# Scores of two heads on 64 partitions each, and softmax loops that step by pairs of units

**Profiler page.** How to read it: one execution, slowest core, us unless ns; L and a number is a source line. 1 busy time by engine, 2 the same in 40 slices (tenths; PEclk the granted TensorE clock), 3 DMA queues, 4 the chain that set the end, 5 groups by cost and what they waited for, 6 DMA issues and landing times. The chain is left out here.

```text
span 2887.7 us, 43155 instructions
## 1 busy us (share of the span) xinstructions
PE 2637.8 (91%) x17316; PEld 1394.6 (48%) x17316; DVE 1088.9 (38%) x2320; ACT 708.5 (25%) x1851; POOL 219.1 (8%) x256
## 2 busy tenths in 40 slices
PE   7999999999999889998799999988899969999997
PEld 3564644665646567655344444435565543322322
DVE  3022440213345665457321212246652552223324
ACT  2134321333322244332111212112342320000000
POOL 1100200000101001012000000001100010000000
PEclk9999999999999999998899999998999969999999
DMA  7243615443614001115899999971102239999995
GB/s 223 82 131 102 172 49 139 110 132 88 157 52 111 1 7 38 65 56 213 321 390 395 401 396 399 384 228 37 28 1 95 95 146 394 407 404 409 410 410 219
DMA packets 268621, 569.96 MB, mean 197 GB/s; under 512 B 12416, under 2 KB 203200, under 8 KB 219328
## 3 DMA queue, kind: packets, MB, share of 16 engines
q1 hardware_dynamic: 256512, 528.69, 50.1%
q0 software_dynamic: 11824, 39.18, 5.1%
q10 hardware_dynamic: 144, 0.14, 0.0%
HBM read 551.53 MB, written 16.42 MB: 197 GB/s over the span
## 5 line engine op out<-in xcount | busy, mean ns | idle before, releaser
L460 PE MATMUL ps<-turned,ring 128*128 128x512 f32 (+1 forms) x1408 | 552.5, 553 | 10.3 <-ACT turned L1594 8.8
L460 PEld LDWEIGHTS ps<-turned,ring 128*128 128x128 f32 x1408 | 270.7, 194 | 280.7 <-issue 260.4
L705 PE MATMUL ps<-ring,mixT 128*128 128x512 f32 x512 | 224.2, 597 | 0.8 <-DVE mixT L1775 0.8
L1249 ACT ACTIVATE work<-ps 128x512 f32<-128x512 f32 x32 | 19.1, 598 | 695.0 <-PE ps L1153 414.7
L506 PE MATMUL ps<-kz,qz 96*128 96x256 f32 (+3 forms) x384 | 166.3, 520 | 24.6 <-DVE qz L2197 8.8
L705 PEld LDWEIGHTS ps<-ring,mixT 128*128 128x128 f32 x512 | 97.0, 192 | 118.8 <-issue 117.4
L1803 ACT ACTIVATE probs_v<-ps,col 128x256 f32<-128x256 f32 (+5 forms) x216 | 136.4, 631 | 72.9 <-DVE col L1753 37.7
L1816 ACT ACTIVATE probsT<-ps 128x512 f32<-128x512 f32 (+3 forms) x280 | 120.1, 455 | 136.0 <-PE ps L546 106.8
L1749 DVE TENSOR_REDUCE col<-ps 128x1 f32<-128x256 f32 (+4 forms) x136 | 78.8, 579 | 176.0 <-PE ps L506 169.7
L471 PE MATMUL ps<-ring,turned 128*128 128x128 f32 x1216 | 140.4, 278 | 4.5 <-ACT turned L1594 4.5
L532 PE MATMUL ps<-const,probs_v 128*128 128x128 f32 x752 | 125.6, 284 | 20.2 <-DVE probs_v L1767 18.1
(11 more groups left out here) (299 smaller groups left out, 3581.1 us busy)
## 6 DMA issues: line engine op xcount, KB each, us to landing
ring<-in_w_gate SPq DMA_DIRECT2D x64, 1024.0 KB
mixT<-in_w_up SPq DMA_DIRECT2D x64, 1024.0 KB, 14.9
ring<-in_w_mod SPq DMA_DIRECT2D x96, 512.0 KB, 4.0
ring<-in_w_up SPq DMA_DIRECT2D x48, 1024.0 KB
ring<-in_w_in SPq DMA_DIRECT2D x82, 512.0 KB, 7.3
turned<-in_w_gate SPq DMA_DIRECT2D x32, 1024.0 KB, 19.3
mixcT<-in_w_down SPq DMA_DIRECT2D x32, 1024.0 KB
probs_v<-in_w_down SPq DMA_DIRECT2D x32, 1024.0 KB
```

Source lines behind the costliest of these rows:

```text
L460: mm = nc.tensor.matmul(ps[:, b, 0:n], w[:, k, :], rhs[:, k, 0:n], start=(k == 0), stop=(k == KD - 1))
L705: mm = nc.tensor.matmul(ps[:, b, :], lhs[:, k, tl * P:(tl + 1) * P], w, start=(k == 0), stop=(k == KD - 1))
```

**Timings so far.**

| what | value |
|---|---|
| time, median of 3 runs | 2884.62 us (2878.33 to 2889.76) |
| the profiled execution, its time | 2889.52 us |
| the profiled execution, its span | 2887.7 us |
| TensorE busy, matmuls | 2637.8 us (91%) |
| TensorE busy, weight loads | 1394.6 us (48%) |
| VectorE busy | 1088.9 us (38%) |
| ScalarE busy | 708.5 us (25%) |
| GpSimd busy | 219.1 us (8%) |
| memory read | 551.53 MB |

**Reference program.**

```
# memory (first block): 4 heads of 64, 512 queries, 256 keys
mem_p = softmax(einsum('bhsd,bhmd->bhsm', mq, mk) * head_scale)
out_mem = einsum('bhsm,bhmd->bhsd', mem_p, mv)

# windowed (second block): 8 query heads over 2 key heads, blocks of 128 queries
s_win = where(valid, einsum('bqhgd,bkhd->bhgqk', qb, kb) * scale, NEG_INF)
s_ctx = einsum('bqhgd,bkhd->bhgqk', qb, kc) * scale          # 256 context keys
p = softmax(concatenate([s_win, s_ctx, s_sink], -1))
out = p[..., :span] @ vb + p[..., span:span + 256] @ vc

# neighbourhood (second block): 4 heads, bias by relative position
s_nb = where(mask, einsum('bqhd,bkhd->bhqk', qr, kr) * scale + bias, NEG_INF)
p = softmax(concatenate([s_nb, s_ctx], -1))

# layer 0 only: the 256 context rows attend to themselves, with the same heads
```

**Modification.** Heads are kept two to a slot: head 2c on partitions 0 to 63 and head 2c + 1 on partitions 64 to 127, which is how the projections leave them. So one instruction evacuates a projection, the rotation writes queries in one instruction, the single windowed key heads are written to both halves, and the zeroing of spare partitions is gone. Scores of two heads are issued alternately on the two halves of the partitions. The loops of all three engines for the memory, windowed, neighbourhood and context units step by pairs: TensorE issues two scores, then the turns of the pair before and its value matmuls; VectorE takes two maxima, then two divisions; ScalarE copies unit i - 2 and then takes the exponential of unit i. The forgetting and latent heads keep the loops and the layout of before.

```diff
+        def by_rows(ph):
+            return ph[0] not in ("fox", "mla")
+
+        def pe_scores_pair(pe, pair):
+            (kind, l, part), t, hh = pair[0]
+            c = hh // 2
+            for u in pair:
+                w = before(u, score_span)
+                if w is not None:
+                    pe.wait_ge(*at("probs", w))
+            q = (QC if kind in ("ca", "cb") else qz)[:, c, t * P:(t + 1) * P]
...
+            elif kind == "nb":
+                parts = [(kz[:, c, :], 0), (KC[:, 2 + c, :], SEQ)]
             else:
                 j0, j1 = max(t - 1, 0), min(t + 1, NT - 1)
                 w = (j1 - j0 + 1) * P
...
+                parts = [(kz[:, part, j0 * P:(j1 + 1) * P], 0)]
+                if w == 2 * P:
+                    parts.append((KC[:, part, :], w))
+                else:
+                    parts += [(KC[:, part, i * P:(i + 1) * P], w + i * P) for i in range(NC)]
+                masked = [(before16, 0)] * (t > 0) + [(causal16, w - P)] * (t < NT - 1)
+            for n, (keys, o) in enumerate(parts):
+                for e, u in enumerate(pair):
+                    R = slice(e * HD, (e + 1) * HD)
+                    mm = nc.tensor.matmul(s_psum(u)[:, o:o + keys.shape[-1]], q[R, :], keys[R, :], start=True, stop=True,
+                                          skip_group_check=True)
...
+        def pe_softmax_pairs(pe, ph):
+            us = joined(ph)
+            for i in range(0, len(us) + 2, 2):
+                if i < len(us):
+                    pe_scores_pair(pe, us[i:i + 2])
+                if i > 0:
+                    for u in us[i - 2:i]:
+                        pe_turn(pe, u)
+                    pe_pv(pe, us[i - 1])
...
-            pe.wait_ge(*at("zero_rows", ("mem", l)))
...
-                pe.wait_ge(*at("zero_rows", ("second", l)))
...
+            if by_rows(ph):
+                for i in range(0, len(us) + 2, 2):
+                    for step in (top, norm):
+                        for u in us[i:i + 2]:
+                            step(u)
+                    for n in range(i, min(i + 2, len(us))):
+                        if between:
+                            between(n)
+                    if i > 0:
+                        leave(us[i - 1])
...
+            if by_rows(ph):
+                for i in range(len(us) + 2):
+                    if i >= 2:
+                        copy(us[i - 2])
+                    if i < len(us):
+                        expo(us[i])
...
+            if not apart:
+                nc.scalar.activation(dst[:, c % 2, 0:n], ps[:, bank_of(job), 0:n], ACT.Copy,
+                                     scale=scale).then_inc(*done("evac_act", job))
+                return
...
-            dst = qz if name == "aq" else kz
-            for e in range(2):
-                R = slice(e * HD, (e + 1) * HD)
-                ins = nc.vector.tensor_tensor(dst[0:HD, 2 * (c % 2) + e, :], rt1[R, :], rot_t[R, :], ALU.add)
+            if name == "aq":
+                ins = nc.vector.tensor_tensor(qz[:, c % 2, :], rt1, rot_t[:, :], ALU.add)
+            else:
+
+                for part in range(2):
+                    R = slice(part * HD, (part + 1) * HD)
+                    for e in range(2):
+                        ins = nc.vector.tensor_tensor(kz[e * HD:(e + 1) * HD, part, :], rt1[R, :], rot_t[R, :], ALU.add)
...
-                nc.gpsimd.memset(qz[HR, :, :], 0.0)
-                nc.gpsimd.memset(kz[HR, :, :], 0.0).then_inc(*done("zero_rows", ("mem", l)))
...
-                nc.gpsimd.memset(QC[HR, :, :], 0.0)
-                nc.gpsimd.memset(KC[HR, :, :], 0.0)
-                nc.gpsimd.memset(qz[HR, :, :], 0.0)
-                nc.gpsimd.memset(kz[HR, :, :], 0.0).then_inc(*done("zero_rows", ("second", l)))
```

More of the change, by code:

```diff
@@ L483, in pe_scores @@
             S = s_psum(u)
[L484 to L503, removed]
+            q = qz[0:KROWS, hh, t * P:(t + 1) * P]
+            parts = [(q, kz[0:KROWS, hh, 0:(t + 1) * P], 0), (unit16, causal16, t * P)]
             for lhs, rhs, o in parts:
@@ L508, in pe_scores @@
             mm.then_inc(*done("scores", u))
+        def by_rows(ph):
[8 more added lines that the diff above has]
+            q = (QC if kind in ("ca", "cb") else qz)[:, c, t * P:(t + 1) * P]
+            masked = []
+            if kind == "mem":
+                parts = [(kz[:, c, 0:CTX], 0)]
+            elif kind == "ca":
+                parts = [(KC[:, part, :], 0)]
+            elif kind == "cb":
+                parts = [(KC[:, 2 + c, :], 0)]
+            elif kind == "nb":
+                parts = [(kz[:, c, :], 0), (KC[:, 2 + c, :], SEQ)]
+            else:
+                j0, j1 = max(t - 1, 0), min(t + 1, NT - 1)
+                w = (j1 - j0 + 1) * P
+                parts = [(kz[:, part, j0 * P:(j1 + 1) * P], 0)]
[9 more added lines that the diff above has]
+                                          skip_group_check=True)
+                    if n == len(parts) - 1 and not masked:
+                        mm.then_inc(*done("scores", u))
+            for u in pair * bool(masked):
+                for mask, o in masked:
+                    mm = nc.tensor.matmul(s_psum(u)[:, o:o + P], unit16, mask, start=False, stop=True,
+                                          skip_group_check=True)
+                mm.then_inc(*done("scores", u))
         def v_block(u, j):
@@ L548, in pe_pv @@
             mm.then_inc(*done("job_done", job))
+        def pe_softmax_pairs(pe, ph):
[7 more added lines that the diff above has]
+                    pe_pv(pe, us[i - 1])
+                for n in (i, i + 1):
+                    if mods_at(ph, n, 0):
+                        pe_mod(pe, mods_at(ph, n, 0))
+                    if mods_at(ph, n, 2):
+                        pe_mod_turn(pe, mods_at(ph, n, 2))
         def pe_softmax(pe, ph):
+            if by_rows(ph):
+                return pe_softmax_pairs(pe, ph)
             us = joined(ph)
@@ L1778, in leave @@
                 ins.then_inc(*done("evac_dve", job))
+            if by_rows(ph):
[8 more added lines that the diff above has]
+                        leave(us[i - 1])
+                    for n in (i, i + 1):
+                        if mods_at(ph, n, 3):
+                            dve_mod(dve, mods_at(ph, n, 3))
+                return
             lag = lag_of(ph)
@@ L1818, in copy @@
                                          ACT.Copy).then_inc(*done("probsT_ready", (u, c)))
+            if by_rows(ph):
+                for i in range(len(us) + 2):
[3 more added lines that the diff above has]
+                        expo(us[i])
+                    if mods_at(ph, i, 1):
+                        act_mod(act, mods_at(ph, i, 1))
+                return
             lag = lag_of(ph)
@@ L1827, in act_softmax, with act_heads @@
                     act_mod(act, mods_at(ph, i, 1))
-        def act_heads(act, name, l, c, r, dst, scale=1.0, heads=True):
+        def act_heads(act, name, l, c, r, dst, scale=1.0):
+            apart = name in ("fq", "fk", "sq", "sk")
             job = (name, l, c, r) if r is not None else (name, l, c)
@@ L2216, in act_second_block @@
             for c in range(2):
-                act_ctx_keys(act, l, ("bk", l, c, 1), 2 + 2 * c)
+                act_ctx_keys(act, l, ("bk", l, c, 1), 2 + c)
             for c in range(2):
@@ L2292, in act_ctx_keys @@
             act.wait_ge(*at("job_done", job))
-            for e in range(2):
-                ins = nc.scalar.activation(KC[0:HD, first + e, :], ps[e * HD:(e + 1) * HD, bank_of(job), 0:CTX], ACT.Copy)
+            if job[0] == "bk":
+                ins = nc.scalar.activation(KC[:, first, :], ps[:, bank_of(job), 0:CTX], ACT.Copy)
+            else:
+                for part in range(2):
+                    for e in range(2):
+                        ins = nc.scalar.activation(KC[e * HD:(e + 1) * HD, part, :],
+                                                   ps[part * HD:(part + 1) * HD, bank_of(job), 0:CTX], ACT.Copy)
             ins.then_inc(*done("evac_act", job))
@@ L2528, in _ @@
                     pool.wait_ge(sem("bias_landed"), 32 * (HEADS * l + hh + 1))
-                    pool.wait_ge(*at("zero_rows", ("second", l)))
                     rows14 = b[:, 64:960].rearrange("p (s k) -> p s k", k=64)
```

**Outcome.** Slower: a run takes 1.5% more time than it did.

The time went from 2883.79 us to 2924.24 us, medians of four runs each (2919.09 to 2938.59 after). The ratio is 1.0149, with a 95% interval of 1.0125 to 1.0173: the change made the kernel slower by 1.5%.

The account below looks back on a forecast made before the run. TensorE was taken to bound the attention loops before, with an added wait making each pair's chain longer; +6 neighbourhood, +17 windowed, +3 memory and context, about 5 given back, sum +21, gave 2906 us, range 2850 to 2936.

Parts of the forecast that it names:

- TensorE bounds the loops of before, and scores side by side halve that part of its work: Second-block and memory attention loops: two heads' scores run side by side, halving about 1.5 us per neighbourhood unit, 1.2 per windowed.
- What is added is a chain: Neighbourhood pairs: old value matmuls wait for the new pair's maximum; about 6.7 us against 6.34, +6 us over 16 pairs.
- The windowed pairs: Windowed heads, no bias add but a sink step: estimated 5.7 us a pair against 5.18, +17 us over 32 pairs.
- Memory and context pairs: The 28 memory and context pairs together were put at +3 us.
- Fewer evacuations, the undivided rotation and the missing zeroing: Fewer evacuations, queries rotated undivided and no zeroing were estimated to give back about 5 us.
- The sum, +21 us, reaches the end: The expert stage starts when attention ends, so the whole +21 us reaches the end: 2906 us.
- The strongest way to the other side: Old pair's turns and value matmuls hide the chain: some 73 us saved, about 2812 us; faster was given 0.21.

**Why the direction was right and the size too small.**

The main cause: the loops by pairs keep only one pair of heads in flight, so each pair's chain through TensorE, VectorE and ScalarE sets the time, and TensorE waits for it. On the kernel before, these loops alone, with the old layout and undivided scores, made the time 2986.3 us against 2881.5, a ratio of 1.034 (1.028 to 1.041). In the six attention stages of the second block (two windowed parts and the neighbourhood heads, in each of two layers) they raised TensorE's idle time from 30 to 93 us; a further 36 us there are the same matmuls at a lower granted clock, mostly in two stages (0.72 and 0.65), so not all of the loss is the chain. The scores side by side shorten that chain, from 7.03 to 5.94 us in a windowed pair and from 7.45 to 6.68 in a neighbourhood pair, and with the rest of the layout they bring the time back to 2924.2 us. That is still over the loop of before, in which TensorE was the bound with 5.05 and 6.34 us. With the whole change TensorE's idle time in the six stages is 123 us, its busy time 57 us less than before.

- **TensorE bounds the loops of before, and scores side by side halve that part of its work.** Right, or nearly: before, TensorE was idle for 30 of the 323 us of the six stages. Four matmuls of 512 columns on the two halves take 1.13 us, as two did before, and TensorE's busy time fell by 72 us, 57 of them in the six attention stages of the second block. The Trainium skill, TensorEngine Tiling (Array Packing), section Tiling Modes, says that different tiles can load weights and multiply in parallel; the trace agrees, with those 1.13 us.
- **What is added is a chain: the value matmuls of the old pair wait for a copy that ScalarE makes only after the new pair's first exponential.** Right, link by link, in the neighbourhood heads: scores 1.60, maximum 1.72, exponential 0.89, copies 1.01, value matmuls 1.46, together 6.68 us, where 6.7 had been worked out (6.55 from rows, the rest allowed for hand-overs). The value matmuls' wait for copies rose from 6.6 to 81.3 us over the six stages. The neighbourhood stages, in layer 0 with four context pairs, grew by 3.8 and 1.7 us, 5.5 us together; 6 had been forecast.
- **The windowed pairs were put at 5.7 us against 5.18, +17 us.** This is the term that was mis-sized: the windowed stages, with their context units in layer 0, grew by 30.0 us (12.7, 7.3, 5.6 and 4.4). The forecast was +0.52 us a pair. The 5.18 us were those of a pair of the last tile in the first part of layer 0, and that same pair took 6.29 us after the change, +1.11. Inner tiles at full clock in layer 1 went from 5.05 to 5.94 us, +0.89. The estimate had no row for the links of a windowed pair: scores 1.62, maximum 1.20, exponential 0.96 (with the sum's read-out and the sink), copies 0.91, value matmuls 1.25. And in the first part of layer 0 VectorE makes convolution taps, 1.67 us per pair while they last, which before stood in two pieces and now stand as one between the divisions and the next maximum: the maximum starts 2.32 us after the scores, where it is 1.62 without taps, and an inner pair takes 6.52 us, where it took 5.45. That stage also ran at a lower clock (0.86 against 0.91), with one inner pair of 7.70 us at the lower level. In the first part of layer 1 a VectorE addition of 128x1 took 2.06 us instead of 0.16 while GpSimd ran an addition of 2.08 us, and the pair took 7.05 us. No run took the taps, the clock and this addition apart.
- **Memory and context pairs at +3 us.** Too low: the two memory stages alone grew by 2.7 and 3.5 us, 6.1 together; the context pairs lie inside the stages of layer 0 and were not separated. Their scores have four buffers, but the loop by pairs gives up the lag of three units there too. With pairs of scores in the old order of the loops the memory took 26.0 and 23.2 us, less than the 26.7 and 24.6 before.
- **Fewer evacuations, the undivided rotation and the missing zeroing give back 5 us.** The stretches between the stages got shorter by 9.6 us up to the end of attention. Of that, 4.7 us lie in the latent attention of layer 1, whose loop is the same in both kernels: it took 29.95 us at a granted clock of 0.77 before and 25.25 us at 0.93 after, which nothing in the forecast had foreseen. What is left is 4.9 us. The estimate had no row behind it, so that it fits is partly luck; which of the three gave how much was not taken apart.
- **The sum, +21 us, reaches the end.** It reaches it: the stretch with the expert stage of layer 0, from one layer's attention to the next, took 815.4 us before and 815.2 after. The sum itself was too small: +35.5 in the six stages, +6.1 in the memory, -9.6 between them, -2.4 behind, 29.6 us between the two traces, and 40 us between the medians. The difference between these two is where the profiled executions lay, 5.7 us above the median before and 5.2 us below it after; of the -9.6, the 4.7 us in the latent attention are clock, which was not forecast.
- **The strongest way to the other side, that turns and value matmuls hide the chain and some 73 us are gained.** It did not happen, since the value matmuls are themselves a link of the chain. With both of ScalarE's copies moved ahead of both exponentials the time fell to 2913.7 us, no further: the wait moved to the scores, which fill both wide buffers and so wait for the second exponential.

A rival was that the layout itself costs: the layout with the old loops took 2986.7 us, and scores on 64 instead of 96 partitions alone 2962.8 us. In both TensorE is busy at a lower clock (113 and 130 us at the lower level of 1.2 GHz in the six stages, idle for 23 and 20 us), while in the changed kernel it is idle for 123 us at the clock of before (47 us at the lower level, against 46). So that cost is real where scores of one head stand alone, and it isn't what the changed kernel pays. What it does pay of it is small: a windowed pair's scores with their masks take 1.52 us up to the first turn, against 1.36 for one undivided unit of 96 partitions, a neighbourhood pair's 1.50 against 1.40; the differences come to some 7 us over 32 and 16 pairs.

Open: with more than two wide score buffers pairs might keep a second pair in flight. As the kernel is laid out, the scores hold half of the accumulation memory and turns and sums the rest, so it was not tried.

**What to carry to other kernels.**

Before two units of a pipelined loop are joined into one step, count what stays in flight: if the pair takes all buffers of a stage, the loop falls back to the latency of the chain, and the work saved on the engine that was the bound turns into waits. Write that chain link by link from the timeline, with each engine's order of issue; the forecast of a pair came within 0.1 us where every link had a row (6.7 against 6.68 us), and was too low where the pair had been estimated without them (5.7 us; 5.94 without side work, 6.29 for the pair that the estimate started from). Side work that an engine does between the links (here the convolution taps) belongs into the chain as soon as the loop steps by larger pieces.

**What the runs showed of the hardware that was not expected.**

- Scores over 64 partitions in place of 96, of which 32 were zeros, with the same instructions in the same order, brought a lower granted clock of TensorE in five of six attention stages: 0.75 instead of 0.94 in one and 0.81 instead of 0.88 in another, though it was busy for 71.27 of 74.42 and 53.03 of 54.78 us. In the six stages the time at the lower level (1.2 GHz) rose from 46 to 130 us. With both halves in use side by side it was 47 us in the changed kernel, but 144 us when such scores ran in the loops of before; and with scores on 96 partitions in the loops by pairs it was 134 us. So neither the half partitions nor the idle time decides it alone, and the runs don't show what the clock goes by.
- In that kernel each change between matmuls on 64 and on 128 partitions cost about 0.12 us on average: a unit of scores, masks and turn took 2.39 instead of 1.91 us, with four such changes, and the weights of the masks were loaded 0.01 us ahead of their matmul where it had been 0.32 us. With two heads to a slot and the old loops, a unit with two such changes took 2.06 us, some 0.08 us for each. The Trainium skill, TensorEngine Tiling (Array Packing), section Tiling Modes, says that a change of the tiling mode drains TensorE; these numbers agree.
- With two heads to a slot and the old loops, the expert loop, which the edit doesn't touch, stopped TensorE once in each round, for up to 4.8 us, and two matmuls of 512 columns then took 1.07 us instead of 0.60 for a while; the stretch with that stage took 880.4 us, instead of 815.2 with the change. In 400 us of it (1500 to 1900 us) one instruction queue loaded 46 packets, against 7 with the change. The Trainium skill, Runtime: NRT & Kernel Launch, section Instruction fetch mechanics, says that a taken branch to a place outside the loaded pages has to fetch it first; the packets agree, but no run here moved the code alone, so the cause is not shown.
